# Recurrence: forget projections behind the output gate, all scans of the next head in the output pass

### What does this kernel compute?

```python
f = lb + (1 - lb) * sigmoid(fpre)          # one per direction: forward and backward forget
k, g = (1 - lb) * sigmoid(-fpre), log(f)
q = silu(hq)
# per direction, in chunks of 64 tokens; b = cumsum of g inside the chunk
a = q_t exp(b_t - b_s) k_s                 # masked, inside the chunk
o = a @ v + (q * exp(b)) @ state
state = exp(b_last) * state + (k * exp(b_last - b))^T @ v
# both directions added, then a norm per token and the output gate
y = o * rsqrt(mean(o**2) + eps) * norm_g * silu(hog)
```

### What does the change do?

The projections of a state pass come in the order query, output gate, forward forget of the next head. ScalarE takes the logs of both directions behind the last backward-forget eviction, and the norm is split in its squares and its log and exponential. VectorE's scans of the next head all stand in the output pass, behind the fourth mask.

```diff
@@ hg_alpha(h), head 0
-                        q[2], ("KV", 4), q[3], f[0], ("KV", 5), f[1], f[2], ("T", 3), ("KV", 6), f[3], og[0], ("KV", 7)]
-                        + og[1:])
+                        q[2], ("KV", 4), q[3], og[0], ("KV", 5), og[1], og[2], ("T", 3), ("KV", 6), og[3], f[0], ("KV", 7)]
+                        + f[1:])
@@ hg_alpha(h), heads 1 and 2
-                return head + [f[0], ("T", 2), f[1], ("KV", 4), f[2], ("KV", 5), ("T", 3), f[3], ("KV", 6), og[0],
-                               ("KV", 7)] + og[1:]
+                return head + [og[0], ("T", 2), og[1], ("KV", 4), og[2], ("KV", 5), ("T", 3), og[3], ("KV", 6), f[0],
+                               ("KV", 7)] + f[1:]
@@ act_program
-            def hg_norm(h, b):
+            def hg_sq(h, b):
...
+            def hg_rms(h, b):
+
+                B = 4 * h + b
                 act.wait_ge(a_sq, B + 1)
@@ act_program, the loop over heads
-                    hg_norm(h - 1, 3)
+                    hg_sq(h - 1, 3)
+                    hg_rms(h - 1, 3)
...
-                        if x[1] == HGF and x[3] == 3:
-                            for qr in range(4):
-                                hg_G(h + 1, 0, qr)
                 if h < 3:
-                    hg_X(h + 1, 0, 0)
-                    hg_X(h + 1, 0, 1)
                     for n in range(4):
+                        if n == 3:
+                            hg_sq(h, 0)
                         hg_evict(HGB, h + 1, n)
-                    hg_G(h + 1, 1, 0)
-                    hg_G(h + 1, 1, 1)
-                    hg_norm(h, 0)
-                    hg_G(h + 1, 1, 2)
-                    hg_G(h + 1, 1, 3)
+                    hg_rms(h, 0)
+                    for qr in range(4):
+                        hg_G(h + 1, 0, qr)
+                    for j in range(2):
+                        hg_X(h + 1, 0, j)
+                        hg_G(h + 1, 1, 2 * j)
+                        hg_G(h + 1, 1, 2 * j + 1)
+                    hg_sq(h, 1)
+                    hg_rms(h, 1)
+                    hg_X(h + 1, 1, 0)
                     hg_E(h + 1, 0, 0)
-                    hg_X(h + 1, 1, 0)
-                    hg_norm(h, 1)
                     hg_X(h + 1, 1, 1)
                     hg_E(h + 1, 0, 1)
+                    hg_sq(h, 2)
+                    hg_rms(h, 2)
                     hg_E(h + 1, 1, 0)
                     hg_E(h + 1, 1, 1)
-                    hg_norm(h, 2)
                     hg_ktok(h + 1, 0)
@@ dve_program, the loop over heads
-                if more:
-                    hg_scan(h + 1, 0, 0)
-                    hg_scan(h + 1, 0, 1)
                 for m in range(8):
                     hg_mask(h, m)
-                    if more and m in (1, 2):
-                        hg_kt(h + 1, 0, m - 1)
                     if m == 3:
                         hg_on(h, 0)
                     if more and m in (3, 4):
-                        hg_scan(h + 1, 1, m - 3)
+                        hg_scan(h + 1, 0, m - 3)
+                    if more and m == 4:
+                        hg_kt(h + 1, 0, 0)
+                        hg_scan(h + 1, 1, 0)
                     if m == 5:
                         hg_y(h, 0)
+                        if more:
+                            hg_kt(h + 1, 0, 1)
+                            hg_scan(h + 1, 1, 1)
                         hg_on(h, 1)
-                    if more and m in (5, 6):
-                        hg_kt(h + 1, 1, m - 5)
+                    if more and m in (6, 7):
+                        hg_kt(h + 1, 1, m - 6)
```

More of the change, by code:

```diff
@@ L1224, in act_program @@
                             hg_evict("mq", h, n)
-                        hg_norm(h, b)
+                        hg_sq(h, b)
+                        hg_rms(h, b)
             def mem_exp(k):
```

### Where does the old version spend its time?

One profiled execution on the slowest core, in us unless ns is written; L12 is line 12 of the kernel. 1 busy time (PEld: TensorE's weight loads), 2 busy tenths in 40 slices (PEclk: granted clock), 3 DMA queues, 4 the chain that ended last, 5 costly groups with the idle time before them and its releaser, 6 DMA issues.

```text
span 1435.8 us, 18991 instructions; the slowest of 8 cores (1422.0 to 1435.8 us)
## 1 busy us (share of the span) xinstructions
PE 1273.9 (89%) x7608; PEld 611.8 (43%) x7608; DVE 779.0 (54%) x1275; ACT 530.8 (37%) x930; POOL 264.4 (18%) x244
## 2 busy tenths in 40 slices
PE   0898999988677689899999996698999999999996
PEld 0444555443334244444444442244444444444442
DVE  2861111256667683444333334999636465474698
ACT  0444777665656653552222221244131201203100
POOL 0007250023233341024443332000000000000000
PEclk9999999999888889999999998999999999999998
DMA  9511004001010042472234205201532131130122
GB/s 201 157 65 41 14 26 61 1 15 23 8 23 8 15 89 59 67 162 33 33 41 58 35 30 140 51 30 30 89 53 36 30 59 30 30 55 5 44 88 103
DMA packets 41064, 76.75 MB, mean 53 GB/s; under 512 B 2448, under 2 KB 25360, under 8 KB 39952
## 3 DMA queue, kind: packets, MB, share of 16 engines
q0 software_dynamic: 30480, 39.85, 18.6%
q1 hardware_dynamic: 10496, 35.69, 7.4%
HBM read 106.99 MB, written 8.39 MB: 80 GB/s over the span
## 4 chain that ended last, share of the span: by engine, by line
PE 66%; DVE 19%; ACT 6%; DMA 4%; issue 4%; POOL 1%; SPq 0%; DVEq 0%; POOLq 0%; ACTq 0%
PE pp L1026 14%; PE pp L987 12%; PE pp L1037 10%; PE pp L992 6%; PE pp L810 4%; DVE big L1296 4%; PE pp L733 3%; DMA big<-x 3%; ACT big L1047 3%; DVE big L1487 3%; PE pp L702 3%; PE pp L730 2%; PE pp L706 2%; PE pp L745 2%; PE pp L807 2%
## 5 line engine op out<-in xcount | busy, mean ns | idle before, releaser
L1047 ACT ACTIVATE big<-pp 128x512 f32<-128x512 f32 (+4 forms) x610 | 387.2, 652 | 661.2 <-PE pp L1026 266.5
L1296 DVE TENSOR_TENSOR big<-pp,big 128x512 f32<-128x512 f32 (+2 forms) x496 | 321.1, 656 | 352.9 <-PE pp L992 153.1
L1026 PE MATMUL pp<-big 128*128 128x512 bf16 x1024 | 227.3, 383 | 0.0
L1037 PE MATMUL pp<-big 128*128 128x512 bf16 x1024 | 222.9, 380 | 0.0
L987 PE MATMUL pp<-big 128*128 128x512 bf16 x768 | 181.4, 379 | 1.2 <-ACT big L1047 1.2
L1037 PEld LDWEIGHTS pp<-big 128*128 128x128 bf16 x1024 | 100.4, 98 | 121.6 <-issue 1.3
L1026 PEld LDWEIGHTS pp<-big 128*128 128x128 bf16 x1024 | 100.5, 99 | 119.8 <-issue 3.3
L810 PE MATMUL pp<-big 128*128 128x512 bf16 x512 | 128.2, 401 | 7.2 <-ACT big L1047 7.2
L987 PEld LDWEIGHTS pp<-big 128*128 128x128 bf16 x768 | 75.1, 98 | 91.7 <-issue 1.3
L992 PE MATMUL pp<-big 128*128 128x512 bf16 x384 | 98.6, 379 | 0.0
L620 POOL TENSOR_TENSOR big<-big 128x512 bf16<-128x512 f32 (+1 forms) x64 | 79.0, 1255 | 58.0 <-DVE big L1391 57.9
(11 more groups left out here) (104 smaller groups left out, 1222.6 us busy)
## 6 DMA issues: line engine op xcount, KB each, us to landing
big<-x SPq DMA_DIRECT2D x32, 512.0 KB, 13.7
big<-w_ff POOLq DMA_DIRECT2D x16, 1024.0 KB, 8.3
y<-big SPq DMA_DIRECT2D x16, 512.0 KB, 2.6
big<-w_mg POOLq DMA_DIRECT2D x8, 768.0 KB, 9.3
big<-lnp SPq DMA_DIRECT2D x8, 512.0 KB, 6.4
big<-w_hgs POOLq DMA_DIRECT2D x16, 256.0 KB, 5.6
big<-nab SPq DMA_DIRECT2D x8, 448.0 KB, 3.5
big<-w_na POOLq DMA_DIRECT2D x3, 1024.0 KB, 16.8
```

The lines of the kernel that those rows point to most:

```text
L1026: pe.go(e.matmul(out=bk, lhsT=w1[g % 2][:, kc, fb * 128:(fb + 1) * 128], rhs=x1T[:, kc, tb * 512:(tb + 1) * 512], start=(kc == 0), stop=(k ...
L1037: pe.go(e.matmul(out=bk, lhsT=hT[g_ % 3][:, fb, i * 128:(i + 1) * 128], rhs=w2[g_ % 3][:, fb, hf * 512:(hf + 1) * 512], start=(g_ == g and ...
L1047: act.go(e.activation(out=out, in_=in_, func=func, scale=scale), s)
L1296: dve.go(e.tensor_tensor(out=out, in0=in0, in1=in1, op=op), s)
```

### How fast was the old version?

| what | value |
|---|---|
| time, median of 3 runs | 1437.54 us (1435.78 to 1438.41) |
| time of the profiled execution | 1437.03 us |
| its span, slowest core | 1435.8 us (cores 1422.0 to 1435.8) |
| PE, DVE, ACT, POOL busy | 89%, 54%, 37%, 18% of the span |
| recurrence, heads 0 to 3 | about 313 to 590 us |
| ScalarE from 380.5 to 448.1 us | 8 table loads, 1283 ns each |

### Faster or slower?

About level: a run takes 0.46% less time than it did.

The changed kernel takes 1430.16 us against 1436.66 us for the kernel before, a ratio of 0.9954 with a 95% interval from 0.9938 to 0.9970. That is 6.5 us less, or 4 to 9 us by the interval. Both medians are over six runs, of which one before and two after were slowed by a lower clock on some cores; the ratio is of the other runs alone.

What follows compares the result with a forecast made beforehand. The prediction took the handover between heads, a chain of waits between TensorE, VectorE and ScalarE, as what counts. A gain of 1.3 us at each of three handovers, 4 us, gave 1433.5 us, range 1429.5 to 1438.0.

Steps and rivals of the forecast that it cites:

- the moved scans: Output pass: VectorE's 5.74 us of next-head forward scans leave the place ahead of the masks, which then start at 476.6.
- the handover between heads: Head 2's output pass, 39.80 us, no engine busy over 25.3: a chain of waits between TensorE, VectorE and ScalarE.
- four of seven table loads saved a head: ScalarE, 1.28 us each, about 5 us a head, mostly in the VectorE-paced state pass; counted as almost nothing.
- the last backward-forget eviction 6.5 us forward: Output pass of head 2: with scans gone from ahead of the masks, this eviction falls from 494.15 to about 487.5.
- VectorE's wait of 8.87 us for it: Output pass: VectorE's wait for the norm, said to move forward with the last backward-forget eviction.
- walk through the queues: Walking both queues, ScalarE's and VectorE's, put the next head's silu load near 515.0 instead of 516.33.
- each of three handovers gains 1.3 us: Next head's silu load comes 1.3 us earlier at each of three handovers, 4 us.
- The way to the other side: Single-buffered scan, exponential and key product chain stretches 2 us more than the 6.5 gained per handover: about 1443 us; slower 0.11.

### Why the time fell as forecast, and what the forecast credited wrongly

The main cause of the gain is the place of one small piece of work in ScalarE's queue: the norm of a head's first block of 512 tokens, by which VectorE scales the outputs before it can go on with its chain. The change does its squares in a time in which ScalarE waited anyway, and puts its log and exponential ahead of two logs of the gate instead of behind them. With only that done to the kernel before, the time fell from 1434.47 to 1427.12 us, by 0.50% (0.38 to 0.63), with all table loads and scans where they were; the whole change gives 0.46% (0.30 to 0.62). With the whole change made and only the norm put back behind two logs, the kernel took 1436.41 us, 0.15% above the kernel before (0.04 to 0.26). So the rest of the change (the moved scans, the order of the projections, the saved loads) gave nothing in sum, with the early norm or without it. In the traces of core 1 it is VectorE's wait for the norm in each output pass, 8.87 us where the norm is late and 6.30 us where it is early, in kernels with the scans on either side of it.

The forecast of 1433.5 us had the direction and nearly the size, but in part by luck: what it credited, the moved scans, gave nothing without the early norm, and what paid, that the wait for the norm gets shorter, its text doesn't name.

- That the handover between heads (the output pass, from a head's last state to the next head's first) is a chain of waits, and that its length sets the time: right. The output passes of heads 1 and 2 fell by 3.3 to 3.6 us each (medians of eight cores), together more than the 6.1 us that the recurrence gained from head 0 to head 3 in all; the state passes gave some of it back.
- That the four of seven table loads saved a head are worth almost nothing: the runs bear it out, but no run saves the loads alone. The kernel with only the norm brought forward keeps all seven and has the whole gain, and the state passes of heads 1 and 2, where the forecast had most of the saving hidden, take 27.7 us with seven loads and 27.7 to 28.1 us with three. What the two loads saved in the output pass are worth apart from the scans is not shown. The Trainium skill, in "ScalarE: Activation LUTs", section "What ACT_TABLE_LOAD costs", prices a switch of tables at about 2.66 us, of which about 1.28 is the load. The trace agrees on the load, 1283 ns, but the first instruction behind it starts as it ends, so a switch cost 1.3 us here. A load in front of a copy that TensorE waited for did cost: with four loads a head put back at other places than the old ones, one such load made TensorE wait 1.09 us, and the kernel took 1431.68 us, 0.13% below the kernel before instead of 0.46%.
- That taking the scans from ahead of the masks brings the last backward-forget eviction 6.5 us forward, and that this is what pays: the size of the move was about right, the credit was wrong. Counted from the end of the states, the eviction came 7.9 us earlier (9.7 us where it was 17.6), but the scans and key products now stand in the same chain behind it and take 7.25 us more there. With the scans moved and the norm left late, the three heads were together 1.2 us longer than before, not shorter. Of the norm the forecast says only that VectorE's wait of 8.87 us for it moves forward with the eviction; that this wait also shrinks by 2.6 us, the step that paid, doesn't stand in it. If its walk through the queues had the earlier norm among its steps, it put the gain down to the scans.
- That each of three handovers gains 1.3 us, 4 us in all: the sum was low by 2 us, and the three are not alike. Heads 1 and 2 gained over 3 us in the output pass. On core 1, head 2, the forecast's walk through the queues had 38.4 us from the first mask to the table load ahead of the next head's silu and the trace has 36.4; over half of the difference is that the last eviction came 9.7 us after the first mask and not 10.9. Head 0 gained nothing: its output pass fell by 0.2 us, and its state pass grew by 0.6. There the scans had stood in a time in which VectorE had to wait for TensorE anyway, and TensorE for ScalarE's logs (5.07 us). With the scans moved and the projections left in the old order, the first mask of head 0 came no earlier (40.4 us behind its first state in both kernels), head 0 took about 4 us longer and the kernel 1435.72 us, no less than before; the new order, which takes the logs out of TensorE's way, brings that mask to 35.6 us and head 0 back to about its old length.
- The way to the other side, that the chain of scan, exponential and key product stretches more than the start gains: it did stretch, by 7.25 us at a handover, against 10.5 us that the norm came earlier (core 1, head 2). Without the 2.6 us of the norm it would have been close to even, as the changed kernel with the norm put back late showed (1436.41 us).

What stays open: how the gain of the earlier norm divides between its squares, done in an idle wait, and its log and exponential, put ahead of two logs. They were not run apart. Nor were the scans, the order of the projections and the loads of the output pass; the runs show only that together they give nothing.

### What carries over to other kernels?

Where a wait stands in the middle of a chain, look at what its releaser has in its queue right ahead of the instruction that releases it: two logs and four squares, 2.6 us, were all of this gain, and a few lines of reordering. Work moved from ahead of such a wait to behind it in the same chain changed little here (7.9 us won ahead of it, 7.25 lost behind it); before crediting a move, add what it wins on one side of the wait to what it costs on the other. When a change has several parts, a forecast that walks through the queues may come out right while the name that it gives the cause is wrong, so undo or make each part alone.

### What did the hardware show that was not expected?

TensorE at times ran a projection at the lower of its two clocks (1.2 instead of 2.4 GHz) after a wait. On core 0 of the changed kernel, in the state pass of head 2, it waited 1.19 us for ScalarE and 0.79 us for VectorE; the query projection behind that, at 450.63 us, took 3.52 us at a granted clock of 0.51, where its neighbours took 1.90 at 1.00. The granted clock of that pass was 0.94, and the pass lasted 29.3 us instead of 27.7. On core 1 the waits at the same place were 0.33 and 0.79 us, the projection took 1.90 us and the clock stayed at 1.00. Cores of one run differ by such pieces, and 1.6 us is about half of what the handover of head 1 or 2 gained; so the stages are compared by the medians of eight cores.
